# Stores of the activation tiles issued from ScalarE's queue instead of SyncE's

**Trace summary.** One profiled execution on the slowest core, in us unless ns is written; L12 is line 12 of the kernel. 1 busy time (PEld: TensorE's weight loads), 2 busy tenths in 40 slices (PEclk: granted clock), 3 DMA queues, 4 the chain that ended last, 5 costly groups with the idle time before them and its releaser, 6 DMA issues. The chain is left out here.

```text
span 3359.3 us, 51290 instructions
## 1 busy us (share of the span) xinstructions
PE 3228.7 (96%) x18212; PEld 2841.3 (85%) x18212; DVE 2459.5 (73%) x5174; ACT 986.5 (29%) x1479; POOL 737.5 (22%) x565
## 2 busy tenths in 40 slices
PE   7999999799999898999999999998999999999998
PEld 5666777588999898999999999987888888888886
DVE  5465455445999879999677777747888888888884
ACT  3222332222121122444322222222333334333332
POOL 0000000000000000000166656644333333433320
PEclk9999999899999999999999999999999999999999
DMA  3111110222211123666799999979999999999983
GB/s 106 39 39 39 52 64 27 77 87 107 70 66 54 52 95 106 205 211 204 272 395 380 380 355 360 361 274 405 384 354 355 350 354 376 382 363 350 350 315 112
DMA packets 323283, 749.96 MB, mean 223 GB/s; under 512 B 22312, under 2 KB 153772, under 8 KB 322016
## 3 DMA queue, kind: packets, MB, share of 16 engines
q1 hardware_dynamic: 144896, 408.18, 33.1%
q0 software_dynamic: 79776, 290.00, 22.8%
q10 hardware_dynamic: 98496, 50.33, 5.1%
HBM read 633.48 MB, written 114.95 MB: 223 GB/s over the span
## 5 line engine op out<-in xcount | busy, mean ns | idle before, releaser
L1169 PE MATMUL u_p<-hn_hi,u_hi 128*128 128x384 f32 x2048 | 700.1, 342 | 19.4 <-DVE u_lo L1158 13.6
L1170 PE MATMUL u_p<-hn_lo,u_hi 128*128 128x384 f32 x2048 | 692.8, 338 | 0.0
L1171 PE MATMUL u_p<-hn_hi,u_lo 128*128 128x384 f32 x2048 | 692.7, 338 | 0.0
L1664 POOL DMA_INDIRECT s_ring<-in_peer_u,row_idx x264 | 333.1, 1262 | 1213.3 <-DVE row_idx L1757 1003.5
L1860 POOL DMA_INDIRECT y_ring<-in_peer_v,row_idx x240 | 354.8, 1478 | 612.8 <-DVE yt L1999 558.5
L1905 PE MATMUL y_p<-v_hi,w_hi 128*128 128x512 f32 x1536 | 475.0, 390 | 12.5 <-DVE w_lo L1990 11.0
L1907 PE MATMUL y_p<-v_lo,w_hi 128*128 128x512 f32 x1536 | 474.2, 390 | 0.0
L1910 PE MATMUL y_p<-v_hi,w_lo 128*128 128x512 f32 x1536 | 474.0, 390 | 0.0
L1169 PEld LDWEIGHTS u_p<-hn_hi,u_hi 128*128 128x128 f32 x2048 | 386.2, 189 | 22.1 <-DVE u_lo L1158 13.4
L1170 PEld LDWEIGHTS u_p<-hn_lo,u_hi 128*128 128x128 f32 x2048 | 386.5, 189 | 0.0
L1171 PEld LDWEIGHTS u_p<-hn_hi,u_lo 128*128 128x128 f32 x2048 | 386.3, 189 | 0.0
(11 more groups left out here) (333 smaller groups left out, 4774.7 us busy)
## 6 DMA issues: line engine op xcount, KB each, us to landing
u_raw<-in_peer_ut SPq DMA_DIRECT2D x128, 512.0 KB
late<-in_peer_v SPq DMA_DIRECT2D x64, 1024.0 KB
down_raw<-in_peer_v SPq DMA_DIRECT2D x64, 1024.0 KB
act_scratch<-act_tile SPq DMA_DIRECT2D x128, 384.0 KB
gate_scratch<-gbuf ACTq DMA_DIRECT2D x6, 4096.0 KB, 16.4
gate_scratch<-late ACTq DMA_DIRECT2D x6, 4096.0 KB, 17.8
late<-act_scratch SPq DMA_DIRECT2D x64, 384.0 KB
late<-gate_scratch SPq DMA_DIRECT2D x64, 384.0 KB
```

The source lines that it names most:

```text
L1169: mm(b, uh[:, s, k, :], hn_hi[:, k, t], start=(k == 0), stop=False)
L1170: mm(b, uh[:, s, k, :], hn_lo[:, k, t], start=False, stop=False)
L1171: last = mm(b, ul[:, s, k, :], hn_hi[:, k, t], start=False, stop=(k == ND - 1))
L1664: nc.gpsimd.indirect_dma_start(out=ring[:, s, :], out_offset=None, in_=src, in_offset=bass.IndirectOffsetOnAxis(ap=idx[:, column:column + ...
```

**Timings so far.**

- time, median of 3 (range): 3363.2 us (3360.08 to 3363.68)
- the profiled execution's own time: 3361.09 us
- its span in the profile: 3359.3 us
- PE (TensorE matmul) busy: 3228.7 us, 96%
- DVE (VectorE) busy: 2459.5 us, 73%
- ACT (ScalarE) busy: 986.5 us, 29%
- POOL (GpSimd) busy: 737.5 us, 22%
- queue q1 (SyncE's): packets, MB, share of 16 engines: 144896, 408.18, 33.1%
- queue q0 (GpSimd's): 79776, 290.00, 22.8%
- queue q10 (ScalarE's): 98496, 50.33, 5.1%
- mean granted TensorE clock: 0.98 of full speed

**Task.**

```python
def block(args):
    xb, eb, gb = args
    a = jax.nn.gelu(jnp.einsum('thkd,td->thk', u_tab[eb], xb).astype(jnp.float32), approximate=False)
    return jnp.einsum('thk,thkd->td', (gb * a).astype(v_tab.dtype), v_tab[eb])
```

**Modification.** Each store is issued by ScalarE, behind the second gelu of its tile and ahead of the high-half copy of tile `e + 2`. SyncE's queue keeps the loads. The last two stores no longer stand behind the first loads of the down phase. Sizes, buffers and semaphores are the same.

```diff
-    def a_store(sp, e, s):
-        sp.wait_ge(gelu_done, 2 * e + 2)
-        sp.dma_start(a_dram[e], av[:, s, :]).then_inc(a_out[s], 16)
+    def a_store(act, e, s):
+        act.wait_ge(gelu_done, 2 * e + 2)
+        nc.scalar.dma_start(a_dram[e], av[:, s, :]).then_inc(a_out[s], 16)
...
                     for s in range(2):
                         u_load(sp, 2 * h + s + 2, s)
-                        a_store(sp, 2 * h + s, s)
                 for e in range(2 * PH, E_TOPK):
                     u_load(sp, e + 2, e % 2)
-                    a_store(sp, e, e % 2)
...
                         u_gelu(act, 2 * h + s, s, 1, h)
+                        a_store(act, 2 * h + s, s)
                         u_high(act, 2 * h + s + 2, s, h + 1)
                 for e in range(2 * PH, E_TOPK):
                     for g in range(2):
                         u_gelu(act, e, e % 2, g, e // 2)
+                    a_store(act, e, e % 2)
                     u_high(act, e + 2, e % 2, e // 2 + 1)
...
                     u_load(sp, e + 2, e % 2)
-                    a_store(sp, e, e % 2)
...
                         u_gelu(act, e, e % 2, g, e // 2)
+                    a_store(act, e, e % 2)
                     u_high(act, e + 2, e % 2, e // 2 + 1)
...
                         u_load(sp, e + 2, p)
-                        a_store(sp, e, p)
...
                             if n // 2 % 2:
+                                a_store(act, e, p)
                                 u_high(act, e + 2, p, half + 1)
...
                     u_load(sp, 2 * j + p + 2, p)
-                    a_store(sp, 2 * j + p, p)
...
                 Pair(sem, s, late[:, s * SLOT:(s + 1) * SLOT]).load(sp, A, a_dram, g_dram, 0, s)
-            for p in range(2):
-                a_store(sp, NK - 2 + p, p)
...
                     for g in range(2):
                         u_gelu(act, 2 * j + p, p, g, j)
+                    a_store(act, 2 * j + p, p)
                     if more:
                         u_high(act, 2 * j + p + 2, p, j + 1)
```

**Predicted.** The prediction took TensorE to set the pace, with the added stores hidden except at three block ends: 3363.2 + 1, about 3364 us, range 3357 to 3371.

**Effect.** Slower: a run takes 0.51% more time than it did.

| | before | after |
|---|---|---|
| time, median of 7 runs each | 3361.73 us | 3376.78 us |
| range of the runs | 3359.53 to 3365.43 | 3369.58 to 3391.09 |
| the profiled execution: time, span | 3361.09, 3359.3 us | 3376.14, 3374.3 us |

The ratio is 1.0051, with a 95% interval from 1.0035 to 1.0066. The time came out above the range of 3357 to 3371 us.

What follows compares the result with a forecast made beforehand.

Steps and rivals of the forecast that it cites:

- What bounds the kernel: Gate-matrix and row-gather stretches: TensorE sets the pace, busy 353.95 of 360 and 539.91 of 540 us; loads' queue runs ahead.
- What is taken away: Loads no longer stand behind gelu and leave up to a tile earlier; ScalarE's short waits go, no time of TensorE.
- What is added to ScalarE: Each tile: ScalarE issues a 0.34 us store before the u_hi copy, hidden because copies run one 8.4 us tile ahead.
- The block ends: Ends of the up phase's blocks, where all engines meet: three at 0.34 us or a little more, about +1 us.
- The hand-over to the down phase: Last block end: first down-phase loads leave earlier but share the transfer engines with the last gathers; counted as nothing.
- The strongest way to slower: Gather stretch: stores and earlier loads take gathers' turns, 0.2 us on 64 tiles or so, 3377 us; slower: chance 0.14.

**Why the prediction was wrong: a store that took 19.27 us to issue.**

The prediction was 3364 us, in a range from 3357 to 3371; measured were 3376.78 us against 3361.73 (ratio 1.0051, interval 1.0035 to 1.0066). **The main cause is one DMA issue.** The first activation store of the row-gather block stands in ScalarE's queue behind the last 4 MB store of the gate matrix. It took 19.27 us to issue instead of 0.34, and ScalarE, which also makes the high halves of the weight tiles, could not make the next one. VectorE waited for it, then TensorE, for 14.2 us, and the clock fell to its lower level.

- **What bounds the kernel (right).** TensorE sets the pace in both stretches that were read, before and after: 539.91 of 540 us busy among the row gathers before, 540.00 after. The old waits of the loads' queue were worth next to nothing: with six stores of the row-gather block put back on SyncE and the loads of the other tiles early, the kernel took 3364.37 us against 3363.44.
- **What is taken away (right).** Each load leaves up to a tile earlier, and no time of TensorE comes from it beyond a wait of at most 1.0 us for one late load, named below.
- **What is added to ScalarE (the step that failed).** The prediction took 0.34 us for each issue, read on SyncE's queue, and held it hidden because the copy is made one tile of 8.4 us ahead. For the steady state that was good: the copy starts 1.21 us after the gelu's start instead of 0.91 (about 1.0 was predicted), and nothing waits. For one store of 128 it was not. The queue that the stores were moved to was not empty: it carries twelve stores of 4 MB, which the page before lists under ScalarE's queue with a median of about 17 us to land, and one of them took 55.0 us. An issue behind one of these can last until shortly before it has landed (2.4 us before, in the changed kernel). Eight microseconds of lead hide 1.3 to 1.6 us, which is what five stores in the gate block took, and do not hide 19.27.
- **The block ends (missed in size).** About +1 us was predicted for three of them, 0.34 us or a little more at each. The traces show -1.1 us at the end of the top-k block, +0.8 at the start of the gate block and +2.3 at the start of the row-gather block (the last copy of the block before it ended 0.6 us later, and TensorE's clock was 0.85 instead of 1.00 in the 10 us around it): together +2.0 us. None of the three is the 0.34 us that was reckoned, and why the first is negative stays open.
- **The hand-over to the down phase, counted as nothing.** It gave 3.0 us back. ScalarE's last gelu was 18.0 us later than before, its first copy of the down phase 16.4 us, and the end of the span 15.0 us.
- **The strongest way to slower.** It named 3377 us, the time that was measured, but by another mechanism, and the agreement is chance: 0.2 us on each tile of the gather stretch, by gathers that lose their turns. That did not happen. From 1700 to 2240 us TensorE is busy throughout.

The size of the loss, from the two traces, at the start of the row gathers, where tile 54 is the first: from tile 54's last gelu to that of tile 56, two tiles later, TensorE at full pace needs 16.8 us; the changed kernel took 34.0 (1655.90 to 1689.92). Of the 17.2 us between, 14.2 are the wait and some 3.1 the half tile at the lower clock. The kernel before lost 1.0 us of its own shortly after, on a late load. The same excess over full pace matches the time lost in the other runs too: 17.2 us in a second profile of the changed kernel (which took 17.0 us more than the kernel before on that chip), 16.2 with just two stores moved to ScalarE (16.8 more), 8.5 with the first two stores of the block put back on SyncE (8.6 more), and 11.8 with the last gate store on SyncE (10.9 more, one execution). Over the whole span the parts add up: 2.0 at the block ends, 17.2 here, less that 1.0 and the 3.0 of the hand-over, make 15.2 us, and the span grew by 15.0.

The runs that show the cause: the kernel before, with just two of its 128 stores issued by ScalarE and SyncE still waiting for the gelus ahead of its later loads, took 3379.23 us and held ScalarE for 18.66 us, so neither the early loads nor the third busy queue is needed for the loss. The changed kernel with the first six stores of that block put back on SyncE took 3364.37 us (the kernel before beside it 3363.44; ratio 1.0003, interval 0.9989 to 1.0017), 16.1 us less than the changed kernel on the same chip. With only two put back the hold moved to the third store (11.45 us; 3370.98 us). With the last gate store given to SyncE instead, ScalarE's store was issued in 0.36 us, and SyncE's next DMA, of 32 KB, took 28.95 us: it is the queue behind the large store that is held, not every queue while the transfer engines are busy. With the gate store cut to half the hold was 6.93 us; that kernel's median was still 3372.67 us, 10.2 more than the kernel before, of which its profile shows 4.2 us at this place; the rest stays open.

Perfetto Trace Analysis, a page of the Trainium skill, says in its section DMA Instruction — HWDGE (DVE, Sync) that the duration reported for such an issue runs until the descriptors are generated and the sequencer is free again, and that transfer engines may begin earlier when more descriptors are generated than fit in the buffer. The trace agrees on the first part: ScalarE's next instruction started 0.22 us after the row of 19.27 us had ended, and the 384 KB landed 3.4 us after that end. No run here shows the descriptors. DMA: Bandwidth & Descriptors, a page of the Trainium skill, says in its section Issuing engines are not separate DMA queues that starting DMAs from several engines saves only the sequencer's time to initiate them, "which is usually small relative to the DMA itself". Here it was small (0.34 us) except behind the gate store, and there the measurement decides: 19.27 us.

Left open: what exactly must be free before a held issue goes on. The hold ended 2.4 us before the gate store had landed in the changed kernel (issued 1644.26, landed 34.0 us later, hold over at 1675.82). It was also 2.4 to 2.6 us at the five short holds of its gate block, and 2.9 with two stores put back. But it was 6.7 us before where SyncE's load of 32 KB was held, and 11.4 us before in the kernel with the half store. The descriptors outstanding at that moment were not measured. No run put packets of another size through the same queue.

**What to carry to other kernels.**

Before a DMA is moved to another engine's queue, look for what already stands in that queue, above all for large stores just ahead, and do not carry the issue's duration over from the old queue. The profile before had no small DMA behind a gate store in ScalarE's queue, so no row of it gave the duration; the 55.0 us in which the last gate store landed, with the first tile store due 11 us behind it, were the sign that it might be long. An engine that computes and also issues is held with its queue, and the hold costs time when other engines wait for its next result: here 17.2 us of TensorE's time for 19.27 us on ScalarE. A lead of one tile hides holds shorter than the tile, and the one store at the change of stages decides, not the 127 others.

**What the runs showed of the hardware.**

- The issue of a DMA of 32 KB took 28.95 us on SyncE's queue behind a 4 MB store, and that of 384 KB took 19.27, 19.22 and 18.66 us on ScalarE's; the issue of the 4 MB store itself took 0.40 us, and that of 384 KB 0.34 us elsewhere.
- Some 14 us behind a 4 MB store that landed in 17.5 to 17.7 us, the issue of 384 KB took 1.3 to 1.6 us; behind one that landed in 15.2 to 16.3 us it took 0.35 to 0.36.
- The same 4 MB store (some 8,200 packets of about 512 B, from 98,496 packets and 50.33 MB for twelve) landed in 15 to 18 us in the gate block, where only the tiles' loads and stores moved beside it. Beside the gathers it landed in 32.0 to 34.0 us where ScalarE was held for 19 us, in 36.1 on SyncE's queue, in 43.5 with two stores put back, and in 53.8 and 55.0 where nothing was held. The longer the other engines kept working, the longer it took; in the changed kernel GpSimd started no gather from 1657 to 1682 us, and what all queues moved fell from 406 to 219 GB/s.
- Half of that store (2 MB) still took 30.9 us to land beside the gathers.
- TensorE ran no matmul from 1664.3 to 1678.5 us; the granted clock was 0.75 from 1665 to 1670 and 0.50 from 1670 to 1680 (the level of 1.2 GHz), and the next half tile took 7.3 us instead of 4.2.
